# A hybrid decoder step on eight cores: the second pair of state matmuls, the sample pairs and a head's last keys each move to a later or earlier place in the order of one chunk

**Profile.** The page is one execution under the profiler, slowest core; times in us unless marked ns, Lnnn a source line. Parts: engine busy times, 40 slices in busy tenths (PEclk is TensorE's granted clock), DMA queues, the critical chain, the costliest instruction groups (busy, mean ns, idle before and its releaser), DMA issues.

```text
span 1607.2 us, 27905 instructions; the slowest of 8 cores (1573.7 to 1607.2 us)
## 1 busy us (share of the span) xinstructions
PE 1418.7 (88%) x8237; PEld 667.8 (42%) x8392; DVE 823.2 (51%) x1472; ACT 677.2 (42%) x1283; POOL 411.4 (26%) x390
## 2 busy tenths in 40 slices
PE   4788698999997999997999998999975999699995
PEld 2444354444443444443444443444432444344443
DVE  1433424776674776674676675676660222123434
ACT  3544323555553565553565555556540111011212
POOL 3120002433352433352333353343340000000001
PEclk9899799999999999998999999999997999899997
DMA  9785025866699876699765599676698222945424
GB/s 178 154 174 93 16 82 95 188 155 162 158 190 196 195 156 162 156 197 196 193 162 156 148 215 204 169 182 164 167 185 200 80 79 60 206 125 180 161 68 139
DMA packets 140283, 246.91 MB, mean 154 GB/s; under 512 B 14411, under 2 KB 53195, under 8 KB 140122
## 3 DMA queue, kind: packets, MB, share of 16 engines
q1 hardware_dynamic: 100046, 205.70, 48.9%
q0 software_dynamic: 40096, 39.41, 17.8%
HBM read 191.11 MB, written 94.11 MB: 177 GB/s over the span
## 4 chain that ended last, share of the span: by engine, by line
PE 66%; DMA 11%; DVE 10%; issue 8%; ACT 2%; POOL 1%; DVEq 0%; SPq 0%; ACTq 0%; POOLq 0%
PE PJ L540 24%; PE PJ L556 9%; DMA ring<-w_in 5%; PE CU L824 3%; PE CU L608 2%; DVE Cst L1206 2%; PE SN L824 2%; PE CU L556 2%; PE PJ L824 2%; DVE st L1301 2%; PE CU L600 2%; PE NUM L556 2%; DVE sm L1299 1%; PE CU L765 1%; DMA yspE<-yTE 1%
## 5 line engine op out<-in xcount | busy, mean ns | idle before, releaser
L540 PE MATMUL PJ<-ring,hnT 128*128 128x512 bf16 x2191 | 525.8, 381 | 26.1 <-DMA ring<-w_in 18.5
L540 PEld LDWEIGHTS PJ<-ring,hnT 128*128 128x128 bf16 x2256 | 206.2, 98 | 278.7 <-issue 55.9
L1206 DVE SCALAR_TENSOR_TENSOR Cst<-Cst,decb,CU 128x512 f32<-128x512 f32 x256 | 179.3, 742 | 67.4 <-PE CU L600 65.7
L1216 DVE SCALAR_TENSOR_TENSOR Css<-Css,decb,CU 128x512 f32<-128x512 f32 x256 | 179.9, 744 | 59.2 <-PE CU L608 59.1
L1452 POOL TENSOR_SCALAR to<-to 128x512 f32<-128x512 f32 x64 | 95.6, 1495 | 382.1 <-ACT to L907 382.1
L970 ACT ACTIVATE Cbf<-Cst,decb 128x512 bf16<-128x512 f32 x256 | 176.2, 713 | 8.7 <-DVE Cst L1204 8.7
L556 PE MATMUL PJ<-hnT,ring 128*128 128x512 bf16 (+1 forms) x729 | 161.6, 372 | 3.3 <-ACT qT L907 2.0
L1008 ACT ACTIVATE GR<-zs,sm 128x512 f32<-128x512 f32 x64 | 46.2, 722 | 213.9 <-POOL sm L1457 213.9
L1434 POOL CAST Csb<-Css 128x2048 bf16<-128x2048 f32 x64 | 120.8, 1888 | 1.6 <-DMA Css<-sC 1.6
L600 PE MATMUL CU<-vt,kw 128*128 128x512 bf16 x250 | 82.7, 380 | 30.6 <-DVE Cst L1206 30.0
L556 PEld LDWEIGHTS PJ<-hnT,ring 128*128 128x128 bf16 x736 | 69.0, 99 | 89.2 <-issue 13.1
(11 more groups left out here) (271 smaller groups left out, 1919.7 us busy)
## 6 DMA issues: line engine op xcount, KB each, us to landing
Css<-sC SPq DMA_DIRECT2D x64, 1024.0 KB, 10.6
C_s<-Css SPq DMA_DIRECT2D x64, 1024.0 KB, 8.1
ring<-w_in POOLq DMA_DIRECT2D x28, 1024.0 KB, 19.2
yTs<-ysp SPq DMA_DIRECT2D x32, 512.0 KB, 7.3
xt<-xp SPq DMA_DIRECT2D x16, 512.0 KB, 8.4
ysp<-yTb SPq DMA_DIRECT2D x16, 512.0 KB, 5.3
ypS<-ypsp SPq DMA_DIRECT2D x32, 256.0 KB, 5.8
xr<-xp SPq DMA_DIRECT2D x16, 512.0 KB, 5.6
```

Of the source, the lines that this page charges most:

```text
L540: ins = e.matmul(out=b[:, :], lhsT=hnT[:, kc, c0:c1], rhs=w[:, kc, :], start=(kc == 0), stop=(kc == 7))
L1206: e.scalar_tensor_tensor(out=cst[:, dc, :], in0=cst[:, dc, :], scalar=decb[:, 4 * c + h:4 * c + h + 1], in1=CU[n % 2][:, :], op0=ALU.mult, ...
L1216: e.scalar_tensor_tensor(out=cst[:, r, :], in0=cst[:, r, :], scalar=decb[:, dcol:dcol + 1], in1=CU[n % 2][:, :], op0=ALU.mult, op1=ALU.add ...
```

**Old kernel.**

| | us |
|---|---|
| median of 3 runs (1592.9 to 1611.31) | 1599.71 |
| profiled execution, its time | 1608.82 |
| profiled execution, span of its slowest core (core 4) | 1607.2 |
| spans of the 8 cores | 1573.7 to 1607.2 |
| PE busy, core 4 | 1418.7 (88%) |
| DVE busy | 823.2 (51%) |
| ACT busy | 677.2 (42%) |
| POOL busy | 411.4 (26%) |

**Computes.**

```python
def mlstm_chunk(carry, inp):
    ...
    s = jnp.einsum('bhtd,bhsd->bhts', q, k) * w_intra
    num = jnp.einsum('bhts,bhsv->bhtv', s, v) + w_inter[..., None] * jnp.einsum('bhtd,bhdv->bhtv', q, C)
    ...
    kw = k * w_state[..., None]
    C_new = decay[..., None, None] * C + jnp.einsum('bhsd,bhsv->bhdv', kw, v)
```

**Patch.** The order on PE becomes, in a step: (queries), k, v, `k_transpose`, `chunk_update(h, c - 1, 2)`, o, `sample_update(h, c, 0)`, `scores`, `y_transpose`, z, `sample_update(h, c, 2)`, `mlstm`, `sample_num`, `chunk_update(h, c, 0)`. At c = 15 the keys of chunk 16 are projected ahead of o, and at c = 16 there is no key block. ACT copies the transposed keys ahead of the third cast, and at c = 15 the keys of chunk 16, after a wait for the state matmuls that last read that buffer. `vmeta` is made earlier in ACT's `head_tile_E`. POOL starts `load(5 * h + 13)` (z of the next head) in step 15 behind the gate product, in place of the start of step 16. DVE's and SP's orders are as before. The whole diff:

```diff
--- before.py
+++ after.py
@@ -412,11 +412,14 @@
             if c % 4 == 1:
                 for fc in range(4):
                     pj(("q", h, c // 4, fc), "A", ("q", h))
-            pj(("k", h, c), "A", ("k", h))
+            if c < 16:
+                pj(("k", h, c), "A", ("k", h))
             pj(("v", h, c), "A", ("v", h))
             tp(("k", h, c))
             if c > 1:
                 tp(("y", h, c - 1))
+            if c == 15:
+                pj(("k", h, 16), "A", ("k", h))
             pj(("o", h, c), "A", ("o", h))
             pj(("z", h, c), "A", ("z", h))
     tp(("y", NH - 1, 16))
@@ -712,17 +715,20 @@
             if c % 4 == 1:
                 for fc in range(4):
                     features("q", h, c // 4, fc)
-            tokens("k", h, c)
-            chunk_update(h, c - 1, 2)
+            if c < 16:
+                tokens("k", h, c)
             tokens("v", h, c)
             k_transpose(h, c)
+            chunk_update(h, c - 1, 2)
+            if c == 15:
+                tokens("k", h, 16)
+            tokens("o", h, c)
             sample_update(h, c, 0)
-            tokens("o", h, c)
             scores(h, c)
             if c > 1:
                 y_transpose(h, c - 1)
+            tokens("z", h, c)
             sample_update(h, c, 2)
-            tokens("z", h, c)
             mlstm(h, c)
             sample_num(h, c)
             chunk_update(h, c, 0)
@@ -937,6 +943,10 @@
             copy_out(("v", h, 0), vE[:, :], func=AF.Copy)
             k_out(h, 0)
             if h > 0:
+                e.wait_ge(pe_cu, cu_pos(h - 1, 0, 3) + 1)
+            e.wait_ge(act_pj, pj_read(("v", h, 0)))
+            e.activation(out=vmeta[:, :], in_=vE[:, :], func=AF.Copy, scale=cfs("ET")[:, 16:17]).then_inc(act_vmeta, 1)
+            if h > 0:
                 gate_norm_E(h - 1)
             if h > 0:
                 e.wait_ge(pool_G, CH(h - 1, 16))
@@ -947,10 +957,6 @@
             copy_out(("z", h, 0), GE[:, :], func=AF.Silu)
             if h > 0:
                 y_out_T(h - 1, 0)
-            e.wait_ge(act_pj, pj_read(("v", h, 0)))
-            if h > 0:
-                e.wait_ge(pe_cu, cu_pos(h - 1, 0, 3) + 1)
-            e.activation(out=vmeta[:, :], in_=vE[:, :], func=AF.Copy, scale=cfs("ET")[:, 16:17]).then_inc(act_vmeta, 1)
             mask_v(h, 0)
             cast(h, 1, 0)
             cast(h, 1, 1)
@@ -973,6 +979,9 @@
             e.wait_ge(pool_rstdE, h + 1)
             e.wait_ge(dve_yln, CH(h, 16))
             e.activation(out=GR[:, :], in_=GE[:, :], func=AF.Copy, scale=sm[:, 10:11]).then_inc(act_GRE, 1)
+
+        def keys(h, c):
+            copy_out(("k", h, c), kw[c % 2][:, :], func=AF.Copy, scale=wcol[:, 8 * c + h:8 * c + h + 1])
 
         def head_chunk(h, c):
             if c % 4 == 1:
@@ -981,13 +990,17 @@
                     e.wait_ge(pe_num, 4 * (4 * h + g - 1))
                 for fc in range(4):
                     copy_out(("q", h, g, fc), qT[g % 2][:, fc, :], func=AF.Copy)
-            copy_out(("k", h, c), kw[c % 2][:, :], func=AF.Copy, scale=wcol[:, 8 * c + h:8 * c + h + 1])
+            if c < 16:
+                keys(h, c)
             if c > 1:
                 cast(h, c, 0)
                 cast(h, c, 1)
             copy_out(("v", h, c), vt[c % 2][:, :], func=AF.Copy)
+            k_out(h, c)
+            if c == 15:
+                e.wait_ge(pe_cu, cu_pos(h, 14, 3) + 1)
+                keys(h, 16)
             cast(h, c, 2)
-            k_out(h, c)
             cast(h, c, 3)
             if c == 1:
                 e.wait_ge(pool_GE, h + 1)
@@ -1446,13 +1459,14 @@
 
         def head_chunk(h, c):
             if c == 16:
-                load(5 * h + 13)
                 load(5 * h + 14)
             e.wait_ge(act_pj, pj_read(("o", h, c)))
             e.tensor_scalar(out=to[:, :], in0=to[:, :], scalar1=1.0, scalar2=None, op0=ALU.add).then_inc(*own.up())
             e.wait_ge(own.sem, own.n)
             e.wait_ge(act_pj, pj_read(("z", h, c)))
             e.tensor_tensor(out=zs[:, :], in0=to[:, :], in1=zs[:, :], op=ALU.mult).then_inc(pool_G, 1)
+            if c == 15:
+                load(5 * h + 13)
             e.wait_ge(dve_var, CH(h, c))
             e.tensor_tensor(out=sm[:, 4:5], in0=sm[:, 1:2], in1=negh[:, :], op=ALU.pow).then_inc(pool_rstd, 1)
             if c < 16:
```

**Estimate beforehand.** PE, the busiest engine, was taken to wait for DVE, whose variance chain POOL holds up. 40 steps x 0.69 = 28 us, plus 3 for z's load, made 31: 1569 us against the median, range 1550 to 1597.

**After the run.** Run time went down by 2.9%.

| | before | after |
|---|---|---|
| median of the runs, us | 1601.11 (4 runs, 1592.9 to 1611.31) | 1555.41 (4 runs, 1548.57 to 1559.21) |
| profiled execution, its time | 1608.82 | 1556.32 |
| span of its slowest core | 1607.2 (core 4) | 1554.8 (core 0) |
| spans of the 8 cores | 1573.7 to 1607.2 | 1520.2 to 1554.8 |

The ratio is 0.9706, with a 95% interval of 0.9663 to 0.9748: the changed kernel is 46 us faster, where 31 was forecast and 1550 to 1597 was the range.

The account below looks back on a forecast made before the run.

Parts of the forecast that it names:

- The bound and the hold of L1299: PE waits on a late DVE; POOL's gate product holds L1299 at 1.29 us, which falls to 0.21 after the change.
- that rival: DVE's variance chain: L1299 keeps its 1.29 us because POOL's product also moves later; step 12.44 us, time 1613, chance 0.08.
- The step: Steps without queries: from 12.05 to 11.36 us, a gain of 0.69, 28 us over 40 steps.
- PE alone: PE's own time for a step without queries: 11.19 us, from a query step of 18.07 less four blocks of 1.72.
- the loop: Variance to key transposes 2.41 us, then 8.95 to the next variance: the new 11.36 us step.
- the first sample pair behind o: Sample pair's bank wait hidden behind o's block, 0.3 us to spare; without it each 0.1 costs 4 us.
- The last keys: Chunk 16's key block moved from step 16 to 15: the same eight matmuls, nothing counted for the two steps.
- z's load: Load issued 3.0 us earlier in step 15, still behind o's load: 1 us a head, 3 us in three heads.
- `vmeta`: Start of a head: PE's 1.94 us wait goes to the third query block; gain 0, at most 6.8 us.
- Late sample states: Rival: from landings of about 15.5 us POOL's cast delays the gate product; at 17, 72 us lost, 1641; chance 0.05.
- Nothing comes of it: Rival: transposes wait for kw as long as state matmuls waited for DVE, chain 0.7 us longer; about 1597, chance 0.12.
- z's weights in time: Rival at a head's start: z's 18.5 us weight waits go and its block runs faster; 1550 us, chance 0.08.

Follow-up runs that it names:

- slow_product_2: Changed kernel plus a POOL instruction over 352 columns ahead of the gate product; step without queries 12.11 us, one run at 1609.48 us.
- no_hold: Kernel before, with L1299 moved behind the two variance instructions on DVE and the copy nbP behind L1305; step 11.54 us, one run at 1603.75 us.
- samples_only: Kernel before, with only the two sample pairs moved one block on; step 11.82 us, ratio 0.999 to the kernel before.
- late_load: Changed kernel with z's load put back to the start of step 16; turn 40.5 us, ratio 0.9885 to the kernel before.
- pair_and_samples: Kernel before, with the second state pair and the sample pairs moved, last keys and loads as they were; step 11.04 us, ratio 0.9808 to the kernel before.
- casts_late: Changed kernel with a head's first two state casts behind ACT's copies of queries and keys; ratio 0.9703 to the kernel before.
- both_more: Changed kernel with o's load in step 13 and a head's first two casts behind ACT's query and key copies; ratio 0.9661 to the kernel before.
- o_load_early: Changed kernel with o's load issued in step 13 behind the gate product, not at the end of step 14; ratio 0.9635 to the kernel before.
- pair_only: Kernel before, with only the second state pair moved behind v and the key transposes; step 12.65 us, ratio 1.0336 to the kernel before.
- slow_product: Changed kernel plus a POOL instruction over 512 columns ahead of the gate product; step without queries 11.22 us, one run at 1593.08 us.

**Why the prediction was right, and where it was off.**

**The bound and the hold of L1299: right.** L1299 takes 0.21 us in all 64 steps, since it now comes after the product (0.09 us after it in the step shown, where 0.06 was figured). In the step of the earlier trace rows it took 0.21 for a reason that the prediction left out: the hold had struck the instruction ahead of it. On core 4 before, the product runs there from 301.84 to 303.11:

```profile
301.87 1.26 DVE L1295 TENSOR_SCALAR nbP<-nsP,decb 128x4 bf16<-128x4 f32 x1 [0.21 <-DVE nsP L1291]
```

So whichever of the two DVE instructions meets the product pays. slow_product_2 shows the other case of that rival: 12.11 with the hold, 1.07 over 11.04. It was figured as 1.08 over the step. The Trainium skill (SBUF — State Buffer, Who interferes with whom) states that of a DVE and a GpSimd instruction that both need the shared ports the first has them for its whole length and the other is blocked, and counts `tensor_scalar`, which L1308 is, among those that can need them; the 1.31 us of an instruction that otherwise takes 0.23, ending 0.02 us after the product, agree. Which of the two came first the records there, 0.02 us apart, do not tell.

**The step: right in kind, undersized.** 11.36 was forecast, 11.04 measured on every core, so the gain in a step is 1.01 and not 0.69. Two terms were too long. PE alone was put at 11.19, by a step with queries less four blocks; that step fell to 17.95 itself, and 17.95 - 6.88 is 11.07. So the step with queries still held 0.12 us. They lay in the query blocks: the third needs the bank that ACT empties with its first copy of the queries, and this copy stands behind `GR`, which needs the variance. In the step of the earlier trace rows, core 4 before, the copy and the first matmul of the third block:

```profile
558.07 0.58 ACT L907 ACTIVATE qT<-PJ 128x512 bf16<-128x512 f32 x1
...
558.90 0.38 PE L556 MATMUL PJ<-hnT,ring 128*128 128x512 bf16 x1
```

That matmul starts 0.35 us after the one before it, where two of a block are 0.22 apart. no_hold has 17.95 as well, with PE's order untouched, and so has samples_only, where L1299 is not held either: the 0.12 us came with the late variance, not from PE's order, and "steps with queries had no such wait" was wrong by this much. And the loop was put at 2.41 + 8.95: measured are 356.58 - 354.26 = 2.32 from the end of the variance to the transposes, and 365.31 - 356.58 = 8.73 on to the next. The second term fell because z starts 3.26 us after the transposes (359.84 - 356.58) and not 3.52; from there to the variance it is 5.47, where 5.43 was figured. Loop and PE now meet: `kw` is ready at 356.42, and v's block ends its issue at 353.12 + 3.44 = 356.56. PE no longer waits for `kw`, where 0.2 was forecast. Over 40 steps the difference of 0.32 is 13 us, nearly all of what the forecast fell short by (15).

**What had to come together: not said.** Each move was costed inside the whole change. That the pair alone makes the step 0.60 longer, because the first sample pair then follows it on the same two banks, stands only in the term for the first sample pair behind o, as a price of 4 us for each 0.1 without that cover. By that price the 1.61 us between 12.65 and 11.04 are 64 us over the 40 steps: the move of the sample pairs, which the prediction costed as hidden with 0.3 us to spare, is what makes the other move a gain at all.

**The last keys: wrong at nothing.** Steps 15 and 16 lost 1.12 us a head together. By pairs without the moved block it would be 2.05, so the move costs 0.9 there. It is not z's load: late_load, with that load back in step 16, has 22.93. Step 15 is a plain step and the block's 1.73 us (12.77 in the median), step 16 only 0.83 shorter than a plain one (10.21). The reason that the prediction gave holds, but has a price: the state pair comes early in step 16 and waits for DVE, here in the first head.

```profile
459.71 0.38 PE L603 MATMUL CU<-vt,kw 128*128 128x512 bf16 x1 [0.28 <-DVE Cst L1219]
```

**z's load: the step that failed.** The prediction held that, issued earlier, it "still stands behind o's load", and took 1 us a head. Against late_load it is worth 5.3, all of the 4.0 us of earlier issue and a little more. What was overlooked is the other side: shorter steps make z's load late. With the load where it was, turns grow from 35.2 to about 40 in samples_only, no_hold, pair_and_samples and late_load alike, and this takes 12 to 17 us back over three heads. The new kernel's turns are as long as those of before: the loss of 5 and the gain of 5 cancel, and the forecast of 1 came near by luck (in the median the turns differ by nothing, in the mean by 1.3 us, on the slowest cores by 2.4). The rule cited there (the Trainium skill, DMA: Bandwidth & Descriptors, Two DMAs through the same engine are not ordered) speaks of the order in which descriptors start. z's load took 18.8 instead of 21.6 us with o's out of the way, which fits that order, though two loads that share a bandwidth would show it too; no run here tells the two apart. But that the gain "would be nearly 0" by it was my conclusion, and the runs contradict it.

**`vmeta`: right.** The wait went where it was forecast, onto the third query block (8.4 us in four waits on core 0, one a head), and casts_late shows its price, 2.0 us a head where z's weights don't hide it.

**The rivals.** Late sample states came, though not as they were priced: POOL's cast waits for `Css` on seven of the eight cores of after, in one to three waits each, all behind the second step of a head (7.4 us in two waits on core 0). Before has such waits on six cores, 5.9 us on one at most. The price of 72 us, for all 48 steps, did not come, but in both_more these waits take back what the shorter turns give. "Nothing comes of it" stood on a chain 0.7 us longer than figured; it was 0.3 shorter. z's weights in time did not come with this change, as forecast, but o_load_early shows what it is worth: 35.2 to 31.5 a turn in the median.

**What to carry to other kernels.**

Before a block is moved past another in an engine's order, list who uses the same PSUM banks directly behind its new place: the pair's move was worth -0.8 us a step on top of the sample pairs' and +0.6 without it. When a loop gets shorter, every transfer whose time does not shrink with it comes late: look up the next load's issue and landing, and move the issues up with the steps (o_load_early, one more load moved, took 3.7 us from a turn in the median). And when an edit's local gain is there but the total stands still, measure the other stretches with one instruction that occurs once in each.

**What the runs showed of the hardware.**

Loads of weights take longer when the steps are shorter, though no byte was added. The median landing of all 28 weight loads on core 0, in the view of DMA issues, for pair_only (step 12.65), before (12.05), and pair_and_samples (11.04):

```profile
ring<-w_in POOLq DMA_DIRECT2D x28, 1024.0 KB, 16.9
```

```profile
ring<-w_in POOLq DMA_DIRECT2D x28, 1024.0 KB, 17.7
```

```profile
ring<-w_in POOLq DMA_DIRECT2D x28, 1024.0 KB, 19.7
```

z's load goes the same way: 17.1, 19.7 and 23.0 us from issue to landing. Each step carries one sample state in and one out whatever its length, so the same load meets more bytes in a microsecond; that this is the cause was not tried apart. The other surprise is how sharply the hold ends: a held DVE instruction was done 0.02 us after POOL's (303.13 beside 303.11 before, 341.05 beside 341.03 in slow_product, 341.71 beside 341.69 in slow_product_2), and 0.15 us between two POOL instructions were enough in slow_product for the next DVE instruction of 0.21 us to be done, at 341.10, before the second began.
